# Order of the meta buffer's zeroing, the late gates and an early score unit in the stick-breaking stage of a hybrid attention layer

**Profile.** How to read it: one execution, slowest core, us unless ns; L and a number is a source line. 1 busy time by engine, 2 the same in 40 slices (tenths; PEclk the granted TensorE clock), 3 DMA queues, 4 the chain that set the end, 5 groups by cost and what they waited for, 6 DMA issues and landing times. The chain is left out here.

```text
span 725.5 us, 11557 instructions; the slowest of 8 cores (711.7 to 725.5 us)
## 1 busy us (share of the span) xinstructions
PE 631.1 (87%) x4427; PEld 564.1 (78%) x4427; DVE 422.0 (58%) x707; ACT 344.2 (47%) x657; POOL 80.3 (11%) x49
## 2 busy tenths in 40 slices
PE   2968999988859999999999995999578989999695
PEld 1967999987848989996888874778466879887584
DVE  4562565557536554999999734576644535443343
ACT  4442665566545551344441133566445747556141
POOL 0000000000011210112016322020130410000000
PEclk9987999999978999999999997999999999999798
DMA  8999587434140642123137686999400200000351
GB/s 219 257 212 257 178 227 221 129 105 150 45 137 16 145 133 94 54 94 123 65 100 203 183 198 130 225 292 175 119 2 0 89 30 2 1 2 2 91 228 58
DMA packets 92789, 90.50 MB, mean 125 GB/s; under 512 B 8927, under 2 KB 82063, under 8 KB 91326
## 3 DMA queue, kind: packets, MB, share of 16 engines
q1 hardware_dynamic: 92734, 89.76, 44.6%
HBM read 66.18 MB, written 22.50 MB: 122 GB/s over the span
## 5 line engine op out<-in xcount | busy, mean ns | idle before, releaser
L465 PE MATMUL p_ps<-h_hi 128*128 128x256 f32 (+1 forms) x240 | 73.4, 306 | 12.7 <-DVE p_stage L669 6.8
L465 PE MATMUL p_ps<-h_lo,h_hi 128*128 128x256 f32 (+1 forms) x240 | 71.4, 297 | 0.0
L1574 DVE TENSOR_TENSOR_SCAN m_rem<-m_rem,key_raw 128x1024 f32<-128x1024 f32 x16 | 36.6, 2287 | 59.0 <-ACT m_rem L1527 59.0
L465 PE MATMUL p_ps<-h_hi,h_lo 128*128 128x256 f32 (+1 forms) x240 | 70.7, 295 | 0.0
L465 PEld LDWEIGHTS p_ps<-h_hi 128*128 128x128 f32 x240 | 48.4, 202 | 14.1 <-issue 10.7
L974 PE MATMUL b_ps<-h_hi,m_w_hi 128*128 128x416 f32 (+1 forms) x160 | 56.6, 354 | 0.4 <-DVE m_stage L1203 0.4
L1156 DVE TENSOR_SCALAR_CACHE_REDUCE plain_ki<-plain_first_keys,b_mids 128x2064 f16<-128x2064 f32 x24 | 56.5, 2354 | 0.0
L974 PE MATMUL b_ps<-h_lo,m_w_hi 128*128 128x416 f32 (+1 forms) x160 | 56.4, 352 | 0.0
L974 PE MATMUL b_ps<-h_hi,m_w_lo 128*128 128x416 f32 (+1 forms) x160 | 56.3, 352 | 0.0
L974 PE MATMUL b_ps<-m_w_hi,h_hi 128*128 128x512 f32 (+1 forms) x136 | 53.4, 393 | 1.3 <-DVE m_stage L1203 1.3
L974 PE MATMUL b_ps<-m_w_lo,h_hi 128*128 128x512 f32 (+1 forms) x136 | 54.0, 397 | 0.0
(11 more groups left out here) (255 smaller groups left out, 1516.1 us busy)
## 6 DMA issues: line engine op xcount, KB each, us to landing
p_xt<-in_x SPq DMA_DIRECT2D x16, 512.0 KB, 5.7
plain_h_hi<-in_w_own SPq DMA_DIRECT2D x15, 512.0 KB, 5.9
plain_h_lo<-in_w_own SPq DMA_DIRECT2D x15, 512.0 KB, 6.2
s_k_c<-m_stage SPq DMA_DIRECT2D x32, 208.0 KB, 2.4
h_hi<-s_k_c SPq DMA_DIRECT2D x12, 516.0 KB, 18.8
key_raw<-in_w_key SPq DMA_DIRECT2D x8, 512.0 KB, 4.0
s_v_c<-plain_h_lo SPq DMA_DIRECT2D x16, 256.0 KB, 3.1
plain_h_lo<-s_v_c SPq DMA_DIRECT2D x16, 256.0 KB, 3.5
```

Of the source, the lines that this page charges most:

```text
L465: ins = nc.tensor.matmul(out, w, h, start=k == 0 and j == 0, stop=k == KT - 1 and j == 2)
L1574: nc.vector.tensor_tensor_scan(upper[:, ::-1], upper[:, ::-1], hidden[:, ::-1], 1.0, ALU.mult, ALU.max).then_inc(upper_done, 1)
```

**Old kernel.**

| what | us |
|---|---|
| time, median of 3 runs | 723.35 (720.73 to 725.88) |
| time of the profiled execution, slowest core | 727.35 |
| span of core 2, the slowest, by its trace | 725.5 |
| spans of the 8 cores | 711.7 to 725.5 |
| TensorE matmuls busy | 631.1 (87%) |
| VectorE busy | 422.0 (58%) |
| ScalarE busy | 344.2 (47%) |
| GpSimd busy | 80.3 (11%) |
| mean DMA rate | 125 GB/s |

**Computes.**

```python
h = rmsnorm(x, g_norm)
proj = einsum('btd,de->bte', h, w_in)              # split into q_a ... q_c, k_c, v_c, g_c
y_a = dsa_mixer(...)                               # top-k of an indexer's scores
y_b = swa_sink_mixer(...)
# stick_breaking_mixer, by blocks of 128 queries
z = einsum('bqhd,bshd->bhqs', q_c, k_c) * D_HEAD ** -0.5
sp = where(causal, softplus(z), 0)
tail = cumsum(sp, axis=3, reverse=True)
a = exp(where(causal, z - tail, -inf))
y_c = einsum('bhqs,bshd->bqhd', a, v_c)
y = concatenate([y_a * silu(g_a), y_b * silu(g_b), y_c * silu(g_c)])
out = rmsnorm(x + einsum('bte,ed->btd', y, w_out), final_norm_g)
```

**Modification.** The last two of the 17 value differences leave the first GpSimd sequence and are issued in the stick-breaking part, behind the zeroing of the meta buffer. The two late gate sigmoids move from the ends of steps 14 and 15 to the ends of steps 15 and 16, and the high and low parts of the finished output one step on. In steps 0 and 1 the first part of the late value product is put between the second and the third score unit; the other three parts stay behind the third. The same instructions run, in another order.

```diff
@@ -743,13 +743,14 @@
 
 
 
-Seam = namedtuple("Seam", "late_product late_high_part late_store wait_scores_taken wait_choice_made wait_keys_stored "
+Seam = namedtuple("Seam", "late_product late_high_part late_store late_difference wait_scores_taken wait_choice_made wait_keys_stored "
                   "wait_products_taken wait_products_made wait_differences wait_values_stored")
 PREVIOUS = 4
 PREVIOUS_FROM = 5
 
 
 LATE = 2
+PARTS = 4
 
 
 def keys_and_choice(nc, ctx, t, h_hi, h_lo, plain, ki, qi, wi, w_raw, scr, c_stored, places, first_keys, early_in):
@@ -762,7 +763,6 @@
     RING, SLOTS, STAGES = 4, 2, 2
 
 
-    PARTS = 4
     CHUNKS = -(-NKEY // BANK)
     cuts = [16 * (NKEY // 16 * i // CHUNKS) for i in range(CHUNKS + 1)]
     prods = [("k", m, c) for m in range(4) for c in range(CHUNKS)] + [("v", None, k) for k in range(TILES)]
@@ -895,6 +895,12 @@
         c0, n = key_tile(k)
         a = 1 if k == 0 else 0
         sp.dma_start(previous_place(k)[a:n], scr["v_c"][c0 + a - 1:c0 + n - 1, :]).then_inc(previous_in[k % PREVIOUS], 16)
+
+    def difference(pool, k):
+        pool.wait_ge(previous_in[k % PREVIOUS], 16 * (k // PREVIOUS + 1))
+        v = value_place(plain, w_raw, k)
+        previous = previous_place(k)[0:key_tile(k)[1]].rearrange("p (k n) -> p k n", k=4)
+        nc.gpsimd.tensor_tensor(v, previous, v, ALU.subtract).then_inc(v_done, 1)
 
     def store_choice(sp, g):
         sp.wait_ge(sel_ready, CHOICE_ORDER.index(g) + 1)
@@ -1041,11 +1047,8 @@
 
         pool.wait_ge(prod_done, KEY_PRODUCTS + PREVIOUS_FROM)
         nc.gpsimd.memset(previous_place(0)[0:1], 0.0).then_inc(v_zero, 1)
-        for k in range(TILES):
-            pool.wait_ge(previous_in[k % PREVIOUS], 16 * (k // PREVIOUS + 1))
-            v = value_place(plain, w_raw, k)
-            previous = previous_place(k)[0:key_tile(k)[1]].rearrange("p (k n) -> p k n", k=4)
-            nc.gpsimd.tensor_tensor(v, previous, v, ALU.subtract).then_inc(v_done, 1)
+        for k in range(TILES - LATE):
+            difference(pool, k)
 
     @block.tensor
     def _(pe):
@@ -1217,13 +1220,14 @@
             elif what == "evac" and is_key[i]:
                 low_part(i)
 
-    def late_product(pe, n):
-
-        for part in range(PARTS):
-            product(pe, len(prods) - LATE + n, part)
+    def late_product(pe, n, part):
+        product(pe, len(prods) - LATE + n, part)
 
     def late_high_part(act, n):
         high_part(act, len(prods) - LATE + n)
+
+    def late_difference(pool, n):
+        difference(pool, TILES - LATE + n)
 
     def late_store(sp, n):
         store(sp, len(prods) - LATE + n)
@@ -1255,7 +1259,7 @@
         for i in range(2):
             engine.wait_ge(v_st[i], 16 * ((TILES + 1 - i) // 2))
 
-    return block, ps, Seam(late_product, late_high_part, late_store, wait_scores_taken, wait_choice_made, wait_keys_stored,
+    return block, ps, Seam(late_product, late_high_part, late_store, late_difference, wait_scores_taken, wait_choice_made, wait_keys_stored,
                            wait_products_taken, wait_products_made, wait_differences, wait_values_stored)
 
 
@@ -1342,7 +1346,7 @@
     S = len(steps)
     SLOTS, REMS = 2, 3
 
-    GATES_AT = [6, S - 2, S - 1]
+    GATES_AT = [6, S - 1, S]
     units, first_unit = [], []
     for s, (g, h) in enumerate(steps):
         first_unit.append(len(units))
@@ -1391,6 +1395,9 @@
     def plan(s):
 
         some = [("unit", u) for u in range(first_unit[s], first_unit[s + 1])] if s < S else []
+        if s < LATE:
+            parts = [("late", (s, part)) for part in range(PARTS)]
+            return some[:SLOTS] + parts[:1] + some[SLOTS:] + parts[1:]
         gs = [("banks", bs) for bs in in_twos(tr.by_step[s - LAG])] if LAG <= s < S + LAG else []
         return mix(some, gs)
 
@@ -1435,6 +1442,8 @@
     def _(pool):
         seam.wait_products_made(pool)
         nc.gpsimd.memset(pT_meta[:], 0.0).then_inc(pT_zeroed, 1)
+        for n in range(LATE):
+            seam.late_difference(pool, n)
 
         def multiply_gates(i):
             pool.wait_ge(share_done, i + 1)
@@ -1496,6 +1505,8 @@
             for what, i in plan(s):
                 if what == "unit":
                     fill(i)
+                elif what == "late":
+                    seam.late_product(pe, *i)
                 else:
                     for b in i:
                         transposes(b)
@@ -1503,8 +1514,6 @@
                             due.append(multiplied[b] - 1)
                     while len(due) > BEHIND or (due and tr.groups[i[-1]][0] % 2 == 0):
                         values(due.pop(0))
-            if s < LATE:
-                seam.late_product(pe, s)
         for n in due:
             values(n)
 
@@ -1549,15 +1558,15 @@
             for what, i in plan(s):
                 if what == "unit":
                     take(i)
-                else:
+                elif what == "banks":
                     for b in i:
                         copy_bank(b)
             if s < LATE:
                 seam.late_high_part(act, s)
             if s in GATES_AT:
                 gate_sigmoids(GATES_AT.index(s))
-            if s - LAG - 1 in closing:
-                high_part(closing[s - LAG - 1])
+            if s - LAG - 2 in closing:
+                high_part(closing[s - LAG - 2])
 
     @block.vector
     def _(dve):
@@ -1594,8 +1603,8 @@
             nc.vector.tensor_tensor(y_c[:, 1, 1 - c, :], prod[:, 1 - c, :], y_c[:, 0, 1 - c, :].bitcast(F32), ALU.subtract).then_inc(y_lo_done, 1)
 
         for s in range(S + LAG + 1):
-            if s - LAG - 2 in closing:
-                low_part(closing[s - LAG - 2])
+            if s - LAG - 3 in closing:
+                low_part(closing[s - LAG - 3])
             if 1 <= s <= S:
                 remainders(s - 1)
             if s - LAG - 1 in closing:
```

**Effect.** The kernel now needs 0.77% less time.

| | before | after |
|---|---|---|
| median of 11 runs, us | 724.49 | 720.42 |
| ratio, 95% interval | | 0.9923 [0.9894, 0.9952] |
| spans of the 8 cores in the profiled run, mean, us | 716.1 | 711.9 |

A forecast was written before the change was run, and what follows sets the result against it. The prediction took TensorE to set the pace, with the gate load held by saturated DMA. The late gates' 8.3 us plus 1.5 us less about 1 us gave 8.8 us: 723.35 - 8.8 = 714.5 us, range 708.5 to 720 us.

The forecast's parts named there:

- a sooner gate load: Late gate sigmoids: the gate load, behind saturated DMA transfers, lands near the old 522.9 us, 0 to 2 us sooner.
- The early unit: Early scores: a quarter of a value product fills TensorE's 1.49 us wait before the third unit; about 1.5 us goes.
- The zeroing: First copy into the meta buffer: zeroing moved ahead of two value differences removes 8 to 10 us of idle and slow clock.
- That later waits absorb it: After the early scores and meta copy: gains reach the end only if nothing later absorbs them; the gate-load wait does.
- the way to the other side: Heads with keys still queued, competing value store, serial wait at stage end: gains spent, some 3 us added, 726 us.
- That the gate load does not follow TensorE: Gate load: it follows the transfers ahead, however early TensorE is; if TensorE's progress released it, gain could be 14 us.
- The 8.3 us term: Late gates: a whole step, 531.25 - 522.97 = 8.3 us between the two sigmoids, no longer follows the gate load.
- The crowded end: End of the stage: the last gate product, high part and low part crowd together and cost about 1 us.

**Why the prediction's range held and its sum was 3 us too large.**

The forecast was 714.5 us from 723.35, a gain of 8.8 us; 5.6 us were measured. From 723.35 us that makes 717.8 us (723.35 x 0.9923), in the range of 708.5 to 720 us. The likeliest outcome named, faster by over 1%, did not come true at 0.8%. The sum of 8.8 us was 8.3 us (the late gates) plus 1.5 us less 1 us, although its text allowed up to 2 us for a sooner gate load. The range held with some luck: the sum was 2.3 us too large at the gates (8.3 less 1, against 5.0) and left out 1.9 us of the next stage, and 0.7 us of scatter in the other direction hid a part of that. Counted by the median alone, 720.42 us, the time lies just above the range.

**The main cause.** The larger part of the gain comes from the two late gate sigmoids, one step later. With them alone the kernel took 0.9916 [0.9860, 0.9971] of the time before. By the traces they shorten the stretch from the last value product to the next stage by 5.2 us (97.6 to 92.4 us) and cost 2.1 us in the next stage (138.5 to 140.6 us). The first part of the late value product, put between the second and the third score unit, gives another 1.9 us, and the zeroing next to nothing: with it in addition to the late gates the stretch took 92.0 us, and with it alone it did not get shorter (97.6 us against 96.6 on the four cores compared). The totals agree with this, but their intervals are too wide to show the shares. The late gates gain because ScalarE runs in order: as long as it stood at the gate load, 3.7 us in the mean of the eight cores (1.6 to 5.8), it copied no banks, and TensorE stood too. One step later the load has landed when ScalarE comes to it.

**The early unit: right in kind and size.** 1.5 us were forecast. The matmul's wait of 1.49 us ahead of the third score unit is gone, and on core 2 its weight load still waits 0.54 us (1.77 us before). From the first score of stick-breaking to the last value product it takes 16.9 us on every core of the kernel before and of every kernel without the early unit, and 15.0 us on every core of the kernel after: 1.9 us. These come ahead of the store of the last values and of the loads queued behind it, so that those are issued sooner too. The whole stretch from the first indexer matmul to the last value product fell by 2.6 us; the other 0.7 us lie ahead of the first score, where nothing was changed.

**The zeroing: the mechanism was right, the size came from one core.** 8 to 10 us of idle time and slow clock were forecast from a wait of 8.38 us on core 2. That was the largest of eight; on the others the same wait was 4.9 to 6.2 us. In the mean the first value multiplication came 7.5 us sooner after the last value product.

**That later waits absorb it: right, but the first absorber was named only as the way to the other side.** The forecast let the gate load swallow the gain. In fact 5.3 us of the 7.5 went 4 us later, ahead of step 4 (the first that reads the keys of head 2), because these keys were still in a saturated queue (DMA share 1.05, 216 GB/s). Their two loads are issued behind the last value product and the store of its values, since they go into a place that this product reads. On core 2, before and then after:

```profile
L1318 SPq DMA_DIRECT2D h_hi<-s_k_c x2: 597/606/614, 443.8 to 444.5; - x2
...
DMA to landing us min/median/max: 8.6/10.5/12.3
```

```profile
L1322 SPq DMA_DIRECT2D h_hi<-s_k_c x2: 597/606/614, 438.0 to 438.7; - x2
...
DMA to landing us min/median/max: 6.6/7.8/8.9
```

In the mean of the cores the keys landed 14.7 us after the last value product before and 15.1 us after it in the kernel after: the zeroing does not move them. Before, step 4 began 1.4 to 3.5 us after they had landed, 2.6 us in the mean, and that was all that the zeroing could gain there. In the kernel after, step 4 began 0.09 us after the landing on each of the eight cores. Another 2.0 us went by step 13: TensorE spent 4.4 us of that stretch at the lower clock behind the stop, and none before. With the scores of heads 2 and 3 taken from keys already there, TensorE did not stop and reached the end of step 13 7.2 us sooner.

The Trainium skill, "DMA: Bandwidth & Descriptors", section "Queues, rings and completion order", states that descriptors are consumed in ring order on each of the DMA engines. The trace agrees: on core 2 the first of the twelve key loads, issued at 438.05 us, landed after 6.6 us, and the ten issued from 442.2 us on landed in the order of their issue, after 9.7 to 25.6 us.

**That the gate load does not follow TensorE: right.** It was forecast to land 0 to 2 us sooner however early TensorE is. Its issue came 2.3 us sooner (300.9 to 298.7 us after the first indexer matmul), about as the last value product did. With TensorE 7.2 us earlier it did not move: 299.2 against 298.5 us, on cores 4 to 7. Only the order of the queue moved it, to 291.9 us; then ScalarE no longer waited, and the stretch from the last value product to the next stage was 7.2 us shorter than with the whole change (85.3 against 92.5 us).

**The 8.3 us term: the step that failed in size.** The forecast took a whole step, 8.3 us, off the end, on the condition that ScalarE still waits for the load after the change. It did not: on six of the eight cores it found the load landed, and on the other two it waited 0.1 and 1.9 us. So the move could save little more than the old wait, 3.7 us. The stretch from step 13 to the next stage fell by 5.0 us (28.6 to 23.5), not 8.3. The forecast condition came true only with heads 2 and 3 on the early keys and the gate load where it was, where ScalarE waited 4.4 to 7.4 us again.

**The crowded end: about right.** About 1 us was forecast for the last gate product, high part and low part. On core 2 ScalarE waits 1.17 and 1.40 us for GpSimd there.

**What the sum lacked: the next stage.** The next stage (the other two mixers, up to the output product) took 1.9 us longer, 140.4 against 138.5 us, with the same instructions. On core 7 it opened like this before, and then after (16 matmuls of the same shape; min/median/max in ns):

```profile
L1847 PE MATMUL a_ps<-plain_h_hi x16: 379/379/454, 528.6 to 531.9; 128*128 128x256 f32 x16
```

```profile
L1856 PE MATMUL a_ps<-plain_h_hi x16: 379/532/631, 525.0 to 530.0; 128*128 128x256 f32 x16
```

The first windows of 10 us of that stage, on the same core, before and after, show the clock:

```profile
528.60:538.60 10.00, 8.29 (x38) 6.44 (x39) 8.19 (x16) 6.22 (x9) 2.35 (x2) 1.00 0.00 0
```

```profile
524.90:534.90 10.00, 8.49 (x31) 6.46 (x32) 6.86 (x7) 5.72 (x8) 2.39 (x2) 0.83 0.00 0
```

By the granted clock, TensorE spent 6.6 us of the next stage at the lower of its two levels (1.2 GHz) before and 11.3 us after, in the mean of the eight cores. The stage's length goes with that time. Before, the four cores with 3.5 to 3.9 us of it took 137.2 to 137.4 us; after, the four with 10.3 to 12.7 us took 140.5 or 140.6 us, and the two with 15.8 us took 142.1 us. A straight line through all 64 core traces of the eight kernels gives 0.39 us of length for each us at the lower level and misses none by more than 0.8 us; by it 4.7 us more make 1.8 of the 1.9 us. No run held the clock fixed.

The loss goes with the late gates. With the zeroing alone, which keeps the gates where they were, the next stage took 138.1 us (137.7 before on the same four cores); with the late gates alone 139.0 us on these four cores in one execution and 140.6 us over all eight in another. Why the clock falls more often there stays open. On four of the eight cores the gap before that stage's first matmul grew from 1.5 to 2.3 us, with gate products now at the end of the stage before; but on the other four it stayed at 1.5 us, and the next stage still took 0.9 to 3.2 us longer.

The Trainium skill, "TensorE: Matmul & The Clock Gate", section "What's actually happening", describes a clock gate that is set by how busy the array has recently been. The trace agrees in so far as all eight cores of the kernel after show half clock at the stop ahead of step 4 or right behind it.

The sum as measured: -2.6 (early unit 1.9, scatter 0.7), -7.5 (zeroing), +5.3 and +2.0 (keys of head 2 and the half clock behind), -5.0 (gates), +1.9 (next stage): -5.9 us, against 5.6 us by the ratio.

**What to carry to other kernels.**

A wait on the page of the slowest core can be the worst of eight draws, as the 8.38 us here was; read the same line on every core before it enters a sum. Freeing a wait in front of a saturated queue was worth only the distance to the next load that is needed, here 2.6 us, so look up when each next operand lands, and move the order of the queue together with the order of the engines. Moving an in-order engine's wait one step later saved about that wait (3.7 us of waiting, 5.0 us of time) and not the whole step of 8.3 us, as the engine then had nothing left to wait for.

**What was not expected of the hardware.**

Half clock did not go away with the stalls. Before, it covered 9.8 us between the last value product and the next stage and 6.6 us of the next stage; after, 8.6 and 11.3 us, although TensorE stood less. With neither the key wait nor the gate wait (scores of heads 2 and 3 from keys already there, gate load issued sooner) it was 1.7 us in the first of these and still 12.2 us in the next stage (means of cores 4 to 7; 9.4 and 4.8 us before on these).
